# Moving one-time loads and their use in a two-block transformer kernel: from an early chunk to the chunk behind the joined pair

### What does this kernel compute?

```python
for l in range(2):                                   # block A
    x = x + 0.5 * rms_norm(swiglu_ffn(rms_norm(x, g), w_gate, w_up, w_down), g_post)
    x = x + rms_norm(hybrid_mixer(rms_norm(x, g)), g_post)
    x = x + 0.5 * rms_norm(swiglu_ffn(rms_norm(x, g), w_gate, w_up, w_down), g_post)
mem_n = rms_norm_2(mem, mem_norm_g)                  # 256 memory rows, once
for l in range(2):                                   # block B
    x = x + rms_norm_2(parallel_mixer(h, positions, ...), g_post)   # rotary tables of the positions
    x = x + rms_norm_2(memory_cross_attention(h, mem_n, ...), g_post)
    x = x + rms_norm_2(swiglu(h, w_gate, w_up, w_down), g_post)

def swiglu(h, w_gate, w_up, w_down):
    return (silu(h @ w_gate) * (h @ w_up)) @ w_down
```

### What was edited?

With one pair, at chunk 5, the diff comes down to this.

- The loads of the constants (0.9 MB) and of the first norm's weights (0.5 MB) start in chunk 7 of the first FFN, not in chunk 2; the loads of the memory rows (1.0 MB) and their weights (0.5 MB) likewise in the third FFN (block A, layer 1).
- VectorE's copies of the constants move from behind chunk 7 to the end of the first FFN, ahead of the last join.
- The rotary angles move from behind chunk 7 of the first FFN into chunk 7 of the second, ahead of the join of the pair's second half; ScalarE's sines go with them.
- The squares and scaling of the memory rows move from behind chunks 8 and 9 to the end of the third FFN, ahead of the last join.
- ScalarE makes the high part of the first gated rows ahead of a weight unit in every FFN; before, it did so in two of the six.

Everything under `TAIL_PAIR`, `PAIRS[0] == 3` and `PAIRS[0] == 4` is off, and the squares of the memory rows are thrown away into another place.

```diff
 PAIRS = (5,)
-HOOK = 7
+TAIL_PAIR = NCHUNK - 3 in PAIRS
...
-    mem_sq = out_a
+    mem_sq = scratch[:, FORMS_AT + 5120:FORMS_AT + 6144].unsqueeze(1).broadcast_to([P, TT, D])
...
+    def rope_here(L, n):
+
+        return not L.b and n == 1 and L.l == 0
...
-            if L.sub0 + j == 0 or (n and L.l == DEPTH - 1):
-                if n:
-                    memory_high(L.l)
-                hidden(0)
-                high(L, k0 + 3 + AHEAD)
-            else:
-                high(L, k0 + 3 + AHEAD)
-                hidden(0)
+            if n and L.l == DEPTH - 1:
+                memory_high(L.l)
+            hidden(0)
+            high(L, k0 + 3 + AHEAD)
...
             for c in range(2, NCHUNK - 1):
...
-                if memory_here(L, n) and c == 2:
+                if memory_here(L, n) and c == PAIRS[0] + 2:
                     memory_load()
-                (chunk_behind if c - 2 in PAIRS else chunk)(k0 + AT["gu", c, 0], c)
-                if L.sub0 + j == 0 and c == 2:
+                if L.sub0 + j == 0 and c == PAIRS[0] + 2:
                     gain(post_g, 0, 1, post_loaded)
                     at, width = CONST["inv_freq"]
                     for at, end in ((P, at), (at + width, CONST_ARRAY.shape[1])):
                         act.dma_start(const[:, at:end], d["const"][:, at:end]).then_inc(const_loaded, 16)
...
-                if L.sub0 + j == 0 and c == 8:
+                (chunk_behind if c - 2 in PAIRS else chunk)(k0 + AT["gu", c, 0], c)
+                if rope_here(L, n) and c == PAIRS[0] + 2:
                     rope()
-                if memory_here(L, n) and c == (9 if NCHUNK - 3 in SECOND or NCHUNK - 4 in SECOND else 8):
-                    memory_std(L.l)
...
             high(L, end - 2 + AHEAD)
+            if memory_here(L, n):
+                memory_std(L.l)
             high(L, end - 1 + AHEAD)
...
+            def first_constants():
+                dve.wait_ge(const_loaded, 16 * 4)
+                V.tensor_copy(sb_ident[:, :], ident).then_inc(*done("start", "ident"))
+                V.tensor_copy(sb_tri[:, :], konst("tri_ge")).then_inc(*done("start", "tri"))
+                V.tensor_copy(sb_bar[:, :], konst("sb_neg")).then_inc(*done("start", "bar"))
+
             def chunk_behind(k, c):
                 ahead = c + 1 in PAIRS
                 join(c - 2)
                 hidden_low(c - 2)
                 weight_low(L, k + 3)
+                if rope_here(L, n):
+                    rope_angles()
                 join(c - 1)
                 hidden_low(c - 1, second_hi, second_lo)
...
-                if L.sub0 + j == 0 and c == HOOK:
-                    dve.wait_ge(const_loaded, 16 * 4)
-                    V.tensor_copy(sb_ident[:, :], ident).then_inc(*done("start", "ident"))
-                    V.tensor_copy(sb_tri[:, :], konst("tri_ge")).then_inc(*done("start", "tri"))
-                    V.tensor_copy(sb_bar[:, :], konst("sb_neg")).then_inc(*done("start", "bar"))
-                    rope_angles()
-                if memory_here(L, n) and c == 9:
-                    memory_rows(L.l)
...
             weight_low(L, end - 2 + AHEAD)
+            if L.sub0 + j == 0:
+                first_constants()
+            if memory_here(L, n):
+                memory_rows(L.l)
             join(c)
             hidden_low(c, hT_hi[:, 2:4, :], hT_lo[:, 2:4, :])
```

More of the change, by code:

```diff
@@ L78, in _ffn_order @@
         c += 1
-    order += [("gu", c, kh) for c in range(NCHUNK - 2, NCHUNK) for kh in range(2)]
+    order += [("gu", b, kh) for b in range(c, NCHUNK) for kh in range(2)]
     return order + [("down", c) for c in range(NCHUNK - 3, NCHUNK)]
@@ L576, in ffn @@
                 gate_up(L, k0 + kh, kh, wg, wu, 0)
-            if ffn_ahead:
+            if ffn_ahead and not TAIL_PAIR:
                 turn_halves(*ffn_ahead, NCHUNK - 1)
@@ L598, in pair @@
                     turn_halves(L, n, c - 3)
-                    turn_halves(L, n, c - 2)
                 square(L, k0 + AT["p", c, 1], wg, 0, c * FC)
-                if c - 3 not in PAIRS:
-                    turn_halves(L, n, c - 2)
+                turn_halves(L, n, c - 2)
                 square(L, k0 + AT["p", c, 7], wu, 0, c * FC)
@@ L616, in ffn @@
                 gate_up(L, end - 4 + kh, kh, wg, wu, c)
-            turn_halves(L, n, c - 2)
+            if not TAIL_PAIR:
+                turn_halves(L, n, c - 2)
             for i in range(3):
                 down(L, end - 2 + i, wd, c - 2 + i)
+            if TAIL_PAIR:
+                turn_halves(L, n, c - 2)
             turn_halves(L, n, c - 1)
@@ L636, in _ @@
                     if (n, kh) == (0, 1):
-                        turn_halves(L, 0, NCHUNK - 1)
+                        if not TAIL_PAIR:
+                            turn_halves(L, 0, NCHUNK - 1)
                         narrow(L, k, d["w_in"], A_LR, RANK)
@@ L682, in _ @@
                     if (n, kh) == (0, 1):
-                        turn_halves(*((Layer("B", l - 1), 0) if l else (Layer("A", DEPTH - 1), 1)), NCHUNK - 1)
+                        if not TAIL_PAIR:
+                            turn_halves(*((Layer("B", l - 1), 0) if l else (Layer("A", DEPTH - 1), 1)), NCHUNK - 1)
                         narrow(L, k, d["w_in_2"], B_FF, 8)
@@ L701, in _ @@
             ffn(L, 0, k, d["w_gate_2"], d["w_up_2"], d["w_down_2"])
-        turn_halves(Layer("B", DEPTH - 1), 0, NCHUNK - 1)
+        if not TAIL_PAIR:
+            turn_halves(Layer("B", DEPTH - 1), 0, NCHUNK - 1)
         for t in range(TT):
@@ L908, in ffn @@
             end, c = k0 + U_FFN - 1, NCHUNK - 1
-            gate_up(L, end - 6, c - 1)
+            if TAIL_PAIR:
+                pe.wait_ge(silu_ready, f * NCHUNK + c - 1)
+                pe.wait_ge(*after("forms", f"c12_{c - 2}", f))
+            else:
+                gate_up(L, end - 6, c - 1)
             gate_up(L, end - 4, c, last)
             down(L, end - 2, c - 2, False)
-            down(L, end - 1, c - 1, False, None, hT, (0, 1))
+            if TAIL_PAIR:
+                down(L, end - 1, c - 1, False, None, (second_hi, second_lo), (0, 1))
+            else:
+                down(L, end - 1, c - 1, False, None, hT, (0, 1))
             down(L, end, c, False, rows_lead(L, j + 1), hT, (2, 3), lambda t: (ffn_out, 1))
@@ L1611, in ffn @@
             high(L, k0 + 2 + AHEAD)
-            if L.sub0 + j == 0 or (n and L.l == DEPTH - 1):
-                if n:
-                    memory_high(L.l)
-                hidden(0)
-                high(L, k0 + 3 + AHEAD)
-            else:
-                high(L, k0 + 3 + AHEAD)
-                hidden(0)
+            if n and L.l == DEPTH - 1:
+                memory_high(L.l)
+            hidden(0)
+            high(L, k0 + 3 + AHEAD)
             silu(L, k0 + 3, 1)
             high(L, k0 + 4 + AHEAD)
+            if PAIRS[0] == 3:
+                act.wait_ge(*after("forms", "rows", f))
+                nc.scalar.activation(sum_hi[:, :, :], sums, ACT.Copy).then_inc(*done("held", "rows_high", f))
             for c in range(2, NCHUNK - 1):
@@ L1624, in ffn @@
                     continue
-                if c in PAIRS:
-                    pair(k0 + AT["p", c, 1], c)
-                    continue
-                if memory_here(L, n) and c == 2:
+                if memory_here(L, n) and c == PAIRS[0] + 2:
                     memory_load()
-                (chunk_behind if c - 2 in PAIRS else chunk)(k0 + AT["gu", c, 0], c)
-                if L.sub0 + j == 0 and c == 2:
+                if L.sub0 + j == 0 and c == PAIRS[0] + 2:
                     gain(post_g, 0, 1, post_loaded)
@@ L1635, in ffn @@
                         act.dma_start(const[:, at:end], d["const"][:, at:end]).then_inc(const_loaded, 16)
-                if L.sub0 + j == 0 and c == 8:
+                if c in PAIRS:
+                    pair(k0 + AT["p", c, 1], c)
+                    continue
+                (chunk_behind if c - 2 in PAIRS else chunk)(k0 + AT["gu", c, 0], c)
+                if rope_here(L, n) and c == PAIRS[0] + 2:
                     rope()
-                if memory_here(L, n) and c == (9 if NCHUNK - 3 in SECOND or NCHUNK - 4 in SECOND else 8):
-                    memory_std(L.l)
             end, c = k0 + U_FFN - 1, NCHUNK - 1
[L1641 to L1645, removed]
+            if TAIL_PAIR:
+                high(L, end - 1)
+                hidden(c - 2)
+                high(L, end)
+                act.wait_ge(halves_ready, L.turns(n, c - 1))
+                silu(L, end - 3, c, 4)
+                hidden(c - 1, second_hi)
+                act.wait_ge(halves_ready, L.turns(n, c))
+                for t in range(TT):
+                    act.dma_start_transpose(halves_T[:, t, :, :],
+                                            halves[:, t, :, :].rearrange("p b n -> p (b n)")).then_inc(halves_turned, 16)
+            else:
+                high(L, end - 3 + AHEAD)
+                join_here(c - 1)
+                act.wait_ge(hid_ready, f * NCHUNK + c)
```

(39 more changed lines are left out.)

### What did one profiled run look like?

The page is one execution under the profiler, slowest core; times in us unless marked ns, Lnnn a source line. Parts: engine busy times, 40 slices in busy tenths (PEclk is TensorE's granted clock), DMA queues, the critical chain, the costliest instruction groups (busy, mean ns, idle before and its releaser), DMA issues.

```text
span 2021.6 us, 24239 instructions
## 1 busy us (share of the span) xinstructions
PE 2000.0 (99%) x9442; PEld 1639.1 (81%) x9442; DVE 1589.3 (79%) x2024; ACT 1169.2 (58%) x1438; POOL 0.2 (0%) x4
## 2 busy tenths in 40 slices
PE   8999999999999999999999999999999999999998
PEld 6788887888888888887888888888888887888887
DVE  6896899778867877899768967966788679667885
ACT  6455657664546555666564646756645466566453
POOL 0000000000000000000000000000000000000000
PEclk9999999999999999999999999999999999999999
DMA  8766764567777675764557767554667674546764
GB/s 261 235 204 183 225 201 146 171 194 208 221 211 240 202 229 171 225 189 146 186 184 208 223 184 212 189 157 148 191 214 215 190 226 161 176 141 186 223 211 121
DMA packets 339122, 394.54 MB, mean 195 GB/s; under 512 B 123824, under 2 KB 235072, under 8 KB 339008
## 3 DMA queue, kind: packets, MB, share of 16 engines
q1 hardware_dynamic: 334912, 381.94, 61.8%
q10 hardware_dynamic: 4096, 11.05, 1.5%
HBM read 365.66 MB, written 1.05 MB: 181 GB/s over the span
## 4 chain that ended last, share of the span: by engine, by line
PE 88%; DVE 6%; DMA 2%; ACT 2%; issue 1%; SPq 1%; ACTq 0%; DVEq 0%
PE ps L739 75%; PE ps L876 5%; DVE w_lo L2113 2%; PE ps L810 1%; DVE scratch L2530 1%; DMA raw<-in_ffn_w_up 1%; PE ps L1361 1%; PE ps L1342 1%; DVE x L2163 0%; ACT w_hi L1421 0%; DMA raw<-in_w_co 0%; DVE scratch L2567 0%; PE ps L925 0%; PE ps L833 0%; DMA x<-in_x 0%
## 5 line engine op out<-in xcount | busy, mean ns | idle before, releaser
L2113 DVE TENSOR_TENSOR w_lo<-raw,w_hi 128x2048 fp32r<-128x2048 f32 x336 | 766.3, 2286 | 135.2 <-ACT w_hi L1421 133.2
L1421 ACT ACTIVATE w_hi<-raw 128x2048 fp32r<-128x2048 f32 (+2 forms) x340 | 643.6, 1897 | 378.5 <-PE ps L739 169.9
L739 PE MATMUL ps<-w_hi,hT_hi 128*128 128x512 f32 x1856 | 731.5, 394 | 0.0
L739 PE MATMUL ps<-w_lo,hT_hi 128*128 128x512 f32 x1856 | 723.5, 390 | 0.0
L739 PE MATMUL ps<-w_hi,hT_lo 128*128 128x512 f32 x1856 | 699.4, 389 | 0.0
L739 PEld LDWEIGHTS ps<-w_hi,hT_hi 128*128 128x128 f32 x1856 | 348.9, 188 | 75.8 <-issue 5.5
L739 PEld LDWEIGHTS ps<-w_hi,hT_lo 128*128 128x128 f32 x1856 | 348.4, 188 | 73.4
L739 PEld LDWEIGHTS ps<-w_lo,hT_hi 128*128 128x128 f32 x1856 | 349.1, 188 | 69.6
L739 PE MATMUL ps<-w_hi,bT_hi 128*128 128x512 f32 x608 | 239.8, 394 | 0.6 <-DVE bT_lo L2204 0.5
L739 PE MATMUL ps<-w_hi,bT_lo 128*128 128x512 f32 x608 | 236.9, 390 | 0.0
L739 PE MATMUL ps<-w_lo,bT_hi 128*128 128x512 f32 x608 | 236.8, 390 | 0.0
(11 more groups left out here) (340 smaller groups left out, 1742.4 us busy)
## 6 DMA issues: line engine op xcount, KB each, us to landing
raw<-in_w_in SPq DMA_DIRECT2D x160, 512.0 KB, 4.6
raw<-in_ffn_w_down SPq DMA_DIRECT2D x88, 512.0 KB, 4.4
raw<-in_ffn_w_gate SPq DMA_DIRECT2D x86, 512.0 KB, 4.1
raw<-in_ffn_w_up SPq DMA_DIRECT2D x86, 512.0 KB, 5.0
raw<-in_w_gate SPq DMA_DIRECT2D x44, 512.0 KB, 4.0
raw<-in_w_up SPq DMA_DIRECT2D x44, 512.0 KB, 5.0
raw<-in_w_down SPq DMA_DIRECT2D x44, 512.0 KB, 4.5
raw<-in_w_out SPq DMA_DIRECT2D x32, 512.0 KB, 4.2
```

The lines of the kernel that those rows point to most:

```text
L739: mm = nc.tensor.matmul(bank(t, half), act[:, tiles[i], t * P:(t + 1) * P], w, start=start and (i, n) == steps[0], stop=stop and (i, n) == ...
L1421: nc.scalar.activation(dst, src, ACT.Copy).then_inc(high_ready, 1)
L2113: V.tensor_tensor(lo, src, flat(hi), ALU.subtract).then_inc(low_ready, 1)
```

### How fast was the old version?

| what | value |
|---|---|
| median of three runs | 2022.29 us (2021.52 to 2022.34) |
| the profiled execution, its own time | 2023.4 us |
| its span in the profile | 2021.6 us |
| TensorE busy | 2000.0 us, 99% of the span |
| TensorE weight loads busy | 1639.1 us, 81% |
| VectorE busy | 1589.3 us, 79% |
| ScalarE busy | 1169.2 us, 58% |
| granted TensorE clock | 0.999 |
| share of TensorE in the chain that ended last | 88% |
| the turn of the pair's first half in the second FFN: issue, and the join that takes it | 537.76, 543.60 |
| low part of the pair's first half in the second FFN, and the down product it feeds | 545.10 to 545.79, 545.94 |
| squares of the memory rows on ScalarE, each | 1.06 us |
| table load for their roots | 1.28 us |
| memory rows scaled on VectorE, each | 1.29 us |

### What was expected?

The prediction took TensorE to bound the kernel (2000.0 of 2021.6 us). Its terms, -1.8 + 3.3 + 3.0 + 1.2 = +5.7 us, gave 2028.0 us; it put the likeliest at 2027.0 us, range 2022.5 to 2031.5.

### Faster or slower?

The edit hardly moved the run time (+0.23%).

The changed kernel takes 2027.64 us (median, 2025.63 to 2029.29), the kernel before in the same rounds 2022.86 us. The ratio is 1.0023, with a 95% interval of [1.0015, 1.0031]: 4.7 us slower by the ratio, 4.8 us between the medians.

A forecast was written before the change was run, and what follows sets the result against it.

The forecast's parts named there:

- the turns might be hidden: The pair's stretched turns may not reach TensorE, so the likeliest time was put at 2027.0 us, not 2028.0 us.
- The stall of the first pair goes, -1.8 us: First FFN's joined pair: TensorE's 1.8 us stall, with constants and gain weights loading in chunk 2, should go: -1.8 us.
- The angles, +3.3 us: Second FFN, ahead of the join of the pair's second half: the angles hold VectorE 4.5 us and delay TensorE, +3.3 us.
- 1.1 us of slack against 4.5 us: Second FFN: low part ready at 550.4, down product begins at 551.49, against 4.5 us of angles: +3.3 us.
- The stretched turns, +3.0 us: Turns of the pair's first half beside the moved loads stretch from 5.8 to 7.8 us, 1.5 us each, twice: +3.0 us.
- The memory rows, +1.2 us: Ahead of an FFN's last join: 2.2 us of slack, memory work pushes the low part by some 3.4 us: +1.2 us.
- The reordered first gated rows and the constants' casts, nothing: Casts (0.7 us) fall into a wait of that length, and the first gated rows have units of slack: no cost.
- The way to a smaller loss: Loads finish before the turns need the queues, TensorE's lead hides the memory rows; only -1.8 and +3.3 stay: 2023.8 us.

### Why the prediction of 2027.0 us was right, and where two of its terms were not

The main cause of the slowdown is the place of the rotary angles. They are 4.4 us of small operations on VectorE, put in the second FFN ahead of the join that feeds the down product of the pair's second half, where the kernel before had 1.1 us of slack. With the angles moved behind that chunk and all else as changed, the kernel took 2022.7 us against 2022.33 before, ratio 1.0000 [0.9991, 1.0009]; with them ahead, 1.0023 [1.0015, 1.0031]. What the trace shows of the rest of the change, -1.8, +1.4 and +0.4 us, adds up to nothing.

The forecast was a sum of four terms, +5.7 us, taken down to +4.7 since the turns might be hidden. It met the measured +4.8 in part by luck, because two errors of opposite sign offset each other: the angles cost 1.3 us more than their term, the stretched turns 2.6 us less than theirs.

- **The stall of the first pair goes, -1.8 us: right.** The constants' load in chunk 2 had held up the turned rows and weights there. After the change TensorE's 1.8 us wait in the first FFN's pair is gone, and with the loads moved alone it is gone too. That kernel took 2021.61 us, ratio 0.9996 [0.9987, 1.0006]; the trace shows the stall gone, the timing alone does not settle so small a gain. That the second FFN starts just 1.79 us earlier (435.44 for 437.23) is in part chance: new waits of 0.40 and 0.49 us are in it, and small gains that were not traced.
- **The angles, +3.3 us: the mechanism right, the size too small.** The step "1.1 us of slack against 4.5 us" gave the wait, and 3.04 us was measured. It left out what the wait does to TensorE: its granted clock fell to half, 1.2 GHz, and the down product behind took 7.10 us for 5.59. Together 4.6 us, nearly the whole result. The Trainium skill says in "TensorE: Matmul & The Clock Gate", under "What's actually happening", that a clock gate follows how busy the array has been; the granted clock of 0.52 over 552.9 to 556.2, right behind the wait, agrees. With half of the angles ahead of the join the wait was 1.03 us, the clock stayed at 1.00, and the product took 5.66 us.
- **The stretched turns, +3.0 us: too large by far.** The term took the DMA that turns the pair's first half to be stretched from 5.8 to 7.8 us, as in chunk 2, and most of the stretch to reach TensorE, in two FFNs. The 5.8 us run from the first issue to the join, the 7.8 from the issue of one transfer to its landing; from issue to join chunk 2 had taken 8.75 us. By that measure the turn now took 6.2 us in the first FFN beside the same load, and 5.6 in the third beside the memory rows' load. TensorE waited 0.40 us for those rows in the first FFN and not at all in the third. In chunk 2 weight loads had been issued ahead of the turn as well as the constants' load; in chunk 7 the weight loads follow the turn. That this made the difference was not tried.
- **The memory rows, +1.2 us: right.** Ahead of the last join they made TensorE wait 1.27 us. With them back behind chunks 8 and 9 that wait is gone and the stretch to the end of the third FFN is 1.4 us shorter (180.14 for 181.51 us).
- **The reordered first gated rows and the constants' casts, nothing: nothing seen.** No wait of TensorE that the profile lists could be put down to them; neither was tried alone.

The way to a smaller loss that the prediction named, turns and memory rows both hidden, came true for the turns alone, nearly.

Along the trace the first FFN gains 1.8 us, the turn's 0.4 included; the second loses 5.1, of which the angles are 4.6 and about 0.5 a wait at its end, where a weight load lands late; the third and what follows lose 1.5, nearly all of it the memory rows; and 0.6 come back in block B, where two of TensorE's waits are 0.42 and 0.13 us shorter. That makes 4.2 us, against 4.3 between the spans of the two profiled executions and 4.8 between the medians. What made the load late and block B's waits shorter was not traced to a cause.

### What carries over to other kernels?

Before one-time work is put into an engine's list, read how long before its use the next result behind it is ready: 1.1 us of slack does not take 4.4 us, while the same work some operations later cost nothing measurable. Price a new wait of a busy TensorE by two terms, the wait and the slow products that may follow it, and look for the second in the granted clock, since busy time hides it. A transfer's delay read beside one set of neighbours is no price beside another: the turn took 8.75 us in one chunk and 6.2 and 5.6 in two others with loads of about the same size. And measure both sides of a comparison between the same two events.

### What did the runs show of the hardware that was not expected?

After an idle stretch of 3.04 us TensorE's granted clock was 0.52 over the next 3.3 us of products (0.43 us each for 0.23), and 1.00 again from 556.2 on. A wait of 3.04 us at the same place showed it again with the memory rows put back (0.83 over 548 to 558, the wait and the slow stretch among it). Waits of 1.03 and 1.27 us left it at 1.00. The first fall turned a 3.0 us wait into 4.6 us. Both falls came at one place of the program, so the runs do not show whether the length of the wait alone decides.
